# A decoder layer on eight cores: copies moved to ScalarE, sums ahead of copies, and last chunks of two projections taken last

### What does this kernel compute?

```python
D_MODEL, BATCH, SEQ, D_FF = 1024, 8, 2048, 4096

def token_mixer(h, cos, sin, ...):
    q_g, k_g, v_g, r_g, a_lr, q_lat, kv_lat, gate_logits = jnp.split(h @ w_in, offsets, axis=-1)
    log_a = jax.nn.log_sigmoid((a_lr @ w_gla_a2 + b_gla_a2).astype(jnp.float32)) / GLA_TAU
    o_gla = gla_chunked(...)
    y_gla = (rms_norm(o_gla) * jax.nn.silu(r_g)) @ w_o_gla
    q = (rms_norm(q_lat, q_a_norm_g) @ w_q_b).reshape(bsz, seq, MLA_HEADS, MLA_QK)
    kv = (rms_norm(kv_lat) @ w_kv_b).reshape(bsz, seq, MLA_HEADS, MLA_NOPE + MLA_V)
    o_mla = mla_causal_attention(q_nope, apply_rope(q_rope), k_nope, apply_rope(k_rope), v)
    y_mla = merge_heads(o_mla) @ w_o_mla
    g_gla, g_mla = jnp.split(jax.nn.sigmoid(gate_logits + b_gate), 2, axis=-1)
    return (g_gla * y_gla + g_mla * y_mla) @ w_out

def reference(x, ...):
    h = layer_norm(x, ln_in_g, ln_in_b)
    mix = token_mixer(h, ...)
    h = layer_norm(DEEPNORM_ALPHA * h + mix, ln1_g[0], ln1_b[0])
    ff = jnp.square(jax.nn.relu(h @ w_ff1[0])) @ w_ff2[0]
    return layer_norm(DEEPNORM_ALPHA * h + ff, ln2_g[0], ln2_b[0])
```

### Which lines change?

In the projection stage six copies out of PSUM per group go from VectorE to ScalarE: two of the keys (`KT`), two of the values (`V`), one of the queries (`qn`) and the copy of the low-rank tile (`alr`). After the last pair of heads the sums of the denominators are copied ahead of the attention outputs, and TensorE spreads them after the second gate tile and not after the first. In the output projection the first four tiles take input chunks 0 to 6 each, and then chunk 7 each; the statistics of these tiles are placed behind tiles 4 to 7. In the down projection the first two tiles take chunks 0 to 13 each, and then 14 and 15 each.

```diff
+KT_BY_ACT, QN_BY_ACT = (0, 2, 3, 4, 6, 7), (0, 2, 4, 5, 6)
+V_BY_ACT = ((0, 0), (0, 1), (1, 0), (2, 0), (2, 1), (3, 0))
...
+            def proj_together(keys, wcols, rhs, ahead, chunk_ready, cols=slice(0, TG)):
+                for key in keys:
+                    claim(*key)
+                n = len(rhs)
+                for chunks in (range(ahead), range(ahead, n)):
+                    for key, (wv, col0) in zip(keys, wcols):
+                        for kc in chunks:
+                            pe.wait_ge(*chunk_ready(kc))
+                            ins = e.matmul(T[key][:, 0:cols.stop - cols.start], wv[:, kc, col0:col0 + P], rhs[kc][:, cols], start=(kc == 0), stop=(kc == n - 1))
+                            if kc == n - 1:
+                                ins.then_inc(T.fills(*key), 1)
...
-                        if i == 0:
+                        if i == 1:
                             spread_sums(3)
...
+                        if (a, c) == (0, 3):
+                            proj_together([('wo', g, i, 0) for i in range(4)], [(wvs[0], i * 128) for i in range(4)], [AR[:, 28 + k, :] for k in range(8)], 7, lambda k: (merged, 8 * g + k + 1), cols)
+                        if (a, c) < (0, 4):
+                            continue
                         proj(('wo', g, c, a), ...)
-                        trailing_stats(g, 1, a, c)
+                        if a:
+                            trailing_stats(g, 1, a, c)
+                        else:
+                            ln_stats(g, 1, 0, ((0,), (1, 2), (3,), (4, 5))[c - 4])
...
+                            if c == 0:
+                                proj_together([('f2', g, hf, i, 0) for i in range(2)], [(wv, i * 128) for i in range(2)], [AR[:, j, :] for j in range(16)], 14, lambda j: (ff_h, 32 * g + 16 * hf + j + 1))
+                            if c < 2:
+                                continue
                             proj(('f2', g, hf, c, 0), ...)
... (ScalarE)
+                act.wait_ge(*T.full('alr', g))
+                e.activation(A4[:, :], T[('alr', g)], AF.Identity, bias=pvc(PV_ONE), scale=1.0).then_inc(T.empties('alr', g), 1)
-                for h in range(0, 8, 2):
+                for h in KT_BY_ACT:
                     copy_out(KT[:, h, g * TG:(g + 1) * TG], ('kt', g, h))
...
-                for tt in range(4):
-                    copy_out(V[:, g * 4 + tt, 0:512], ('v', g, tt, 0))
-                for h in range(0, 8, 2):
+                for tt, half in V_BY_ACT:
+                    copy_out(V[:, g * 4 + tt, half * 512:(half + 1) * 512], ('v', g, tt, half))
+                for h in QN_BY_ACT:
                     copy_out(AR[:, 5 + h, :], ('qn', g, h))
... (VectorE takes the tiles that are in none of the three lists, and no longer copies alr)
-                attention_sums(g, p - 1)
+                attention_copies(g, p - 1)
+                attention_sums(g, p - 1)
...
                 attention_sums(g, 3)
+                attention_copies(g, 3)
```

More of the change, by code:

```diff
@@ L824, in pe_program @@
                             pe.wait_ge(s, n)
+                            if (a, c) == (0, 0):
+                                proj_together([('f2', g, 1, i, 0) for i in range(2)], [(wv, i * 128) for i in range(2)], [AR[:, j, :] for j in range(16)], 14, lambda j: (ff_h, 32 * g + 16 + j + 1), cols)
+                            if (a, c) < (0, 2):
+                                continue
                             proj(('f2', g, 1, c, a), wv, c % 2 * 128, [AR[:, j, :] for j in range(16)], chunk_ready=lambda j: (ff_h, 32 * g + 16 + j + 1), cols=cols)
@@ L1190, in ln2_chunk, with attention_copies @@
                 e.tensor_scalar(out, R32[:, c, :], pvc(PV_LN2_G + c), pvc(PV_LN2_B + c), ALU.mult, ALU.add).then_inc(out_ready, 1)
-            def attention_sums(g, p):
+            def attention_copies(g, p):
                 OT = XIN[:, 2 * (p % 2):2 * (p % 2) + 2, :]
@@ L1200, in attention_sums @@
                     e.tensor_copy(OT[:, hl, :], T[('o', g, p, hl)]).then_inc(T.empties('o', g, p, hl), 1)
+            def attention_sums(g, p):
                 dve.wait_ge(*T.full('sum', g, p))
@@ L1418, in dve_program @@
                 e.tensor_tensor(KR[:, t0:t0 + TG], TMP[:, 5, :], TMP[:, 6, :], ALU.add).then_inc(k_rope, 1)
[L1419 to L1423, removed]
+                for h in range(8):
+                    if h not in KT_BY_ACT:
+                        copy_out(KT[:, h, t0:t0 + TG], ('kt', g, h))
                 if g == NG - 1:
@@ L1426, in dve_program @@
                 for tt in range(4):
-                    copy_out(V[:, g * 4 + tt, 512:1024], ('v', g, tt, 1))
+                    for half in range(2):
+                        if (tt, half) not in V_BY_ACT:
+                            copy_out(V[:, g * 4 + tt, half * 512:(half + 1) * 512], ('v', g, tt, half))
                 for hb in range(2):
-                    for h in (hb * 4 + 1, hb * 4 + 3):
-                        copy_out(AR[:, 5 + h, :], ('qn', g, h))
+                    for h in range(4 * hb, 4 * hb + 4):
+                        if h not in QN_BY_ACT:
+                            copy_out(AR[:, 5 + h, :], ('qn', g, h))
                     for pl in range(2):
```

### What does the profiler show before the change?

How to read it: one execution, slowest core, us unless ns; L and a number is a source line. 1 busy time by engine, 2 the same in 40 slices (tenths; PEclk the granted TensorE clock), 3 DMA queues, 4 the chain that set the end, 5 groups by cost and what they waited for, 6 DMA issues and landing times.

```text
span 1411.2 us, 24459 instructions; the slowest of 8 cores (1403.5 to 1411.2 us)
## 1 busy us (share of the span) xinstructions
PE 1311.0 (93%) x7919; PEld 659.8 (47%) x8016; DVE 745.2 (53%) x1362; ACT 784.2 (56%) x1333; POOL 83.4 (6%) x157
## 2 busy tenths in 40 slices
PE   3869999999989999999989999999999999999996
PEld 2334547444444446544434344654443434556455
DVE  6644556544674456626455345663645334656235
ACT  2447677324387675514358667551446767667135
POOL 1000000000000000000000000000000000000000
PEclk9989999999999999999999999999999999999998
DMA  8736979999783967999682396799978117676981
GB/s 159 111 58 96 150 117 168 197 185 184 137 172 78 158 124 121 205 186 183 133 164 83 56 158 120 141 203 183 181 134 150 56 46 129 129 134 118 163 150 60
DMA packets 44537, 193.45 MB, mean 137 GB/s; under 512 B 4992, under 2 KB 9344, under 8 KB 27136
## 3 DMA queue, kind: packets, MB, share of 16 engines
q0 software_dynamic: 23824, 153.10, 64.6%
q1 hardware_dynamic: 20160, 38.35, 8.9%
q10 hardware_dynamic: 432, 0.43, 0.1%
HBM read 329.49 MB, written 15.47 MB: 244 GB/s over the span
## 4 chain that ended last, share of the span: by engine, by line
PE 74%; ACT 8%; DVE 7%; issue 7%; DMA 3%; another core or an unknown queue 1%; DVEq 0%; ACTq 0%; POOL 0%; SPq 0%; POOLq 0%
PE psb L459 53%; PE psb L737 4%; ACT AR L1072 3%; PE psb L482 3%; PE psb L652 3%; PE psb L632 2%; DMA ws<-wstream 2%; PE psb L683 1%; DVE AR L1505 1%; PE psb L630 1%; PE psb L544 1%; PE psb L540 1%; DVE xin L1200 1%; PE psb L596 1%; DMA AR<-x 1%
## 5 line engine op out<-in xcount | busy, mean ns | idle before, releaser
L459 PE MATMUL psb<-Rb,ws 128*128 128x512 bf16 x2036 | 468.7, 381 | 13.6 <-DMA ws<-wstream 6.0
L459 PE MATMUL psb<-AR,ws 128*128 128x512 bf16 (+1 forms) x2403 | 467.8, 346 | 13.6 <-DVE AR L1498 4.2
L459 PEld LDWEIGHTS psb<-AR,ws 128*128 128x128 bf16 x2432 | 236.0, 98 | 226.8 <-issue 27.5
L459 PEld LDWEIGHTS psb<-Rb,ws 128*128 128x128 bf16 x2096 | 203.0, 98 | 257.0 <-issue 28.3
L1112 ACT ACTIVATE TMP<-psb 128x512 f32<-128x512 f32 x128 | 73.8, 602 | 201.9 <-PE psb L459 189.6
L1072 ACT ACTIVATE AR<-psb 128x1024 bf16<-128x1024 f32 (+1 forms) x144 | 139.0, 976 | 51.2 <-PE psb L630 49.4
L1545 POOL DMA_DIRECT2D ws<-wstream x151 | 80.9, 536 | 1271.5 <-PE psb L459 1146.2
L1505 DVE TENSOR_TENSOR AR<-TMP 128x512 bf16<-128x512 f32 x128 | 85.3, 687 | 68.7 <-ACT TMP L1112 68.6
L652 PE MATMUL psb<-AR,V 64*128 64x512 bf16 (+3 forms) x640 | 96.1, 353 | 25.4 <-DVE AR L1449 14.9
L996 ACT ACTIVATE AR<-R 128x256 bf16<-128x256 f32 (+1 forms) x104 | 48.0, 461 | 116.5 <-DVE R L1330 67.4
L632 PE MATMUL psb<-AR,KT 64*128 64x512 bf16 (+3 forms) x640 | 85.1, 349 | 7.1 <-DVE TMP L1438 4.4
(11 more groups left out here) (162 smaller groups left out, 1474.5 us busy)
## 6 DMA issues: line engine op xcount, KB each, us to landing
ws<-wstream POOLq DMA_DIRECT2D x135, 1024.0 KB, 12.7
ws<-wstream POOLq DMA_DIRECT2D x8, 768.0 KB, 10.4
AR<-x_features SPq DMA_DIRECT2D x12, 512.0 KB, 47.4
h_spill<-AR SPq DMA_DIRECT2D x24, 256.0 KB, 22.6
out<-TMP SPq DMA_DIRECT2D x24, 256.0 KB, 3.5
R<-h_spill SPq DMA_DIRECT2D x24, 256.0 KB, 4.2
ws<-wstream POOLq DMA_DIRECT2D x10, 512.0 KB, 10.2
xin<-x SPq DMA_DIRECT2D x6, 512.0 KB, 13.6
```

The lines of the kernel that those rows point to most:

```text
L459: ins = e.matmul(T[key][0:m, 0:cols.stop - cols.start], wv[:, kc, col0:col0 + m], rhs[kc][:, cols], start=(kc == 0), stop=(kc == n - 1))
```

### What were the times without the change?

| what | value |
|---|---|
| median of 3 runs | 1417.53 us |
| the profiled execution's own time | 1413.18 us |
| its span on the slowest core (all cores 1403.5 to 1411.2) | 1411.2 us |
| granted TensorE clock, mean of that core | 0.988 |
| TensorE busy | 1311.0 us, 93% |
| ScalarE busy | 784.2 us, 56% |
| VectorE busy | 745.2 us, 53% |
| DMA | 193.45 MB at 137 GB/s |
| chain that ended last, share of TensorE | 74% |

### Did it help?

Run time stayed within half a per cent, down by 0.39%.

The changed kernel takes 1411.16 us (median of 9 runs), the kernel before 1416.52 us over its 9 runs here. The ratio is 0.9961, with a 95% interval of 0.9950 to 0.9972: 5.5 us less, small but clear of noise. Single disturbed executions reached 1522 us and are left out of the ratio.

A forecast was written before the change was run, and what follows sets the result against it. TensorE, busy 93% of the span, was taken as the bound, so only gaps could be won: 4.3 + 2 + 2.5 + 1.5 = 10.3 us, cut to 8.5 us off 1417.5 us, giving 1409 us, range 1402 to 1416.5 us.

The forecast's parts named there:

- The way to the other side: Bursts of four and two fills cost more than the waits they hide, the sums' gain ends at the merge: 1420 us.
- the reordering: First gate stage: last pair's sums ahead of the attention copies, a second gate tile covering the rest, gives 4.3 us back.
- The copies moved to ScalarE: Projection stage: less waiting on the low-rank copy (2.4 us) and slightly less on the rope products, together 2.5 us gained.
- The output projection: Four tiles together hide 4.2 us of waiting for the last merged chunk; half is kept, 2 us gained.
- The down projection: 3.1 us of waits on last hidden chunks go, third tile's bank waits cost 1.6 us: net 1.5 us gained.

### Why was the prediction right in its total and wrong in two of its four terms?

The forecast was 1409 us, 8.5 us off; the kernel took 1411.16 us, with a ratio of 0.9961 to the kernel before, 5.5 us off. The direction was right and the time within the range, but the total hides two steps with the wrong sign, and so it is in part luck: two terms forecast as 3.5 us of gain (2 and 1.5) came out as a loss of 5.5 us (3.3 and 2.2) by stage length, the time between two fixed weight loads of TensorE on the median core, summed over the four groups of tokens. The way to the other side that the forecast had named, bursts of fills that cost more than the waits they hide, did come about; the reordering kept its gain, and the time stayed under that of before.

**The main cause of the gain: the order of two reads on VectorE.** Forecast: copying the last pair's denominators ahead of its attention outputs gives 4.3 us back. This was right. With this reordering alone, and nothing else of the change, the kernel ran at 0.9963 of the time before (0.9949 to 0.9977), and the first gate stage was 4.5 us shorter over the four groups. The matmul that spreads the sums had waited 1.1 us per group on average (1.21 us in group 1), because VectorE spent 1.29 us on two copies first that TensorE did not need yet. With the sums ahead but the spreading matmul in its old place behind the first gate tile, the stage was 4.7 us shorter and the matmul's idle time was 0.0: the later place, which the forecast counted in, adds nothing that the stage length shows.

**The copies moved to ScalarE: right in size, in part for another reason.** Forecast 2.5 us, of which most from the low-rank copy (2.4 us of waits). With the copies alone the ratio was 0.9980 (0.9966 to 0.9994), 2.8 us. The wait on the low-rank copy vanished, and the wait of the first scores on the rope products hardly moved, 4.4 to 4.1 us, because VectorE had been waiting for fills there (0.17 to 0.60 us idle before most of its copies in the timeline before). The projection stages of groups 1 to 3 gave 1.0 us and the attention of group 0 gave 0.8 us. Group 1 gave nothing on the median core. The forecast had expected part of it to be lost there to the weights, and the waits for them in that stage did grow: 0.4 to 0.7 us on three cores before, 1.0 to 2.1 us on four cores with the copies alone, none on the others. Not foreseen: 1.05 us came in the linear attention, two stages later. In group 1 TensorE had waited 0.3 us there for ScalarE's copy of the state and in group 3 0.2 us for a tile of VectorE, and both waits are gone; why these came earlier is open.

**The output projection: the step that failed.** Forecast: four tiles together hide the 4.2 us of waits for the last merged chunk, half is lost to the bursts, 2 us are kept. Measured: the second gate stage and the output projection together became 3.3 us longer, and with the output projection as before and all else changed, the kernel ran at 0.9938 and these stages at +0.4 us. The forecast priced the end of the burst (the fifth tile's wait for its bank, 0.78 us, was there), but not its beginning. The burst asks for all four banks before its first matmul, and the fourth bank still holds the last tile of the projection before it, which VectorE reads at just that time. So TensorE idled 1.12 us before the burst, where before it had run seven chunks first and then waited 1.04 us. With one edit, each tile waiting for its own bank just before its first chunk, the idle time before the burst was gone, the kernel took 1402.06 us (0.9921 of before, 0.9900 to 0.9942), and the two stages were 2.3 us shorter than before. So the forecast 2 us were in the idea of taking the last chunk late, and the up-front wait for banks cost 5.6 us (3.3 + 2.3).

**The down projection: the other step that failed.** The down projection runs in two halves; taking its first two tiles together was to remove 3.1 us of waits for the last hidden chunks and to cost 1.6 us at the third tile, net 1.5 us gained. Measured: the first half became 2.2 to 2.3 us longer, 0.74 us in each of groups 1 to 3, and with the down projection as before and all else changed it was back at 111.15 us, against 111.30 us before and 113.46 us changed. The cost had the right cause and was under-sized, 0.4 us expected for 0.74 us per group. The gain did not come, for two reasons. First, the 3.1 us were two waits on one core, both at the start of the second half, in groups 0 and 1 (1.6 and 1.5 us), where VectorE's work for the next group's input comes between its last hidden chunks. In the profiled run before, cores 1, 4 and 6 have 2.6 to 3.1 us of such waits and the other five 0.2 us or none; with the down projection as before in an otherwise changed kernel one core had 3.5 us and the other seven 0.2 to 0.7 us. The row of one core was taken for a cost of all. Second, where the pair did hide such a wait, it came back a little later. On core 3 of the changed kernel, at the second half in group 0:

```profile
322.29 0.81 PE L473 MATMUL psb<-AR,ws 128*128 128x512 bf16 x3 [0.27 <-DVE AR L1543]
...
323.45 3.74 DVE L1210 TENSOR_SCALAR AR<-AR,PV 128x512 f32<-128x512 f32 x8
...
327.11 1.88 DVE L1365 TENSOR_TENSOR R<-R,psb 128x512 f32<-128x512 f32 x3
...
328.71 0.38 PE L555 MATMUL psb<-AR,ONES 128*128 128x512 bf16 x1 [2.15 <-ACT AR L1026]
```

The wait for hidden chunks is down to 0.27 us, but VectorE then spends 3.74 us on the next group's input before it reads the first output tile, and the statistics matmul behind that read waits 2.15 us. The half took 34.92 us there; on core 4 of the kernel before, with waits for hidden chunks of 2.8 us in all, it took 34.97 us. Two cores of two kernels are no proof, but the equal lengths point to VectorE as what set them, with or without the two tiles together. The Trainium skill (Perfetto Trace Analysis, Matmuls) says that independent groups of matmuls should rotate through banks so that the read-out of one overlaps the next group's matmuls. A pair that ends together on a ring of two banks gives that overlap up for the tile behind it, and the trace agrees: the third tile waits 0.58 us for the first read, and not at all when the two tiles end one after the other.

**The sum.** The reordering gave 4.5 to 5 us and the copies 2.8 us; of these 7.5 us the output projection took back 3.3 us and the down projection 2.2 us by stage length. That leaves about 2 us, and 5.5 us were measured. From the first matmul of the attention of group 0 to the end, the median core of the profiled runs was 1.7 us faster than before with the whole change, 5.4 us with the reordering alone and 2.8 us with the copies alone, so the parts close to about 1 us there; what is missing lies in the start or between the cores. The interval of the ratio is 1.6 us to each side and those of the single parts are 2 us. The start of the kernel, which was 1.4 to 2.8 us shorter than in the run before in every later profiled run, whether it was changed or not, is one place where it may lie; this is open. By whole times the undoing of the down projection's part (0.9959) can't be told from the changed kernel (0.9961); that it costs is shown by stage length only.

### What carries over to other kernels?

When several accumulation tiles are interleaved to defer a late operand, wait for each tile's buffer just before its own first matmul; a wait for all at the head moved the stall to the front here, because the last buffer of the ring still held the tile that the stage before had just written. Before deferring an operand, check that the wait to be hidden is in the very stage where the buffers are to be filled together, in every repetition and on several cores, and that the ring has more buffers than the burst has tiles; afterwards look whether the wait has only moved to the next consumer, as it did here to the statistics. And where a queue of reads empties PSUM, put first the read on which the bounding engine waits: here swapping the order of reads gave by itself as much as the whole change.

### What was not expected of the hardware?

The idle time that the profile lists before a matmul was smaller than what the stage gained when the wait went. In the gate stage 1.1 us were listed per group (4.3 us in four), and the stage became 1.28 us shorter in groups 1 to 3. The weight loads come closer: in group 1 their gap before the spreading matmul was 1.67 us before and is 0.42 us in the changed kernel, where nothing is waited for, so 1.25 us of it was the wait, against 1.21 us listed. Before the four-tile burst 1.12 us are listed, and the weight loads show a gap of 1.58 us at the same place, part of which may be there without a wait:

```profile
538.96 3.57 PEld L473 LDWEIGHTS psb<-AR,ws 128*128 128x128 bf16 x32 [1.58 <-issue]
```

The stages' lengths by weight loads repeat between runs, and between kernels that don't differ in a stage, to 0.1 us in many of them (28.37 us and 27.63 us for the down projection's first half in groups 1 to 3 with and without the two tiles taken together, in all eight traces), while whole times of the same kernel spread over 4 us. The second half, with up to 5 us between the cores of a run, is the exception. For effects of 1 to 3 us the stage length is the sharper measure.
